# Hybrid decoder layer on one core: a second pair of input-projection blocks moves into the front stage, and the order behind it changes

**Profile.** One profiled execution on the slowest core, in us unless ns is written; L12 is line 12 of the kernel. 1 busy time (PEld: TensorE's weight loads), 2 busy tenths in 40 slices (PEclk: granted clock), 3 DMA queues, 4 the chain that ended last, 5 costly groups with the idle time before them and its releaser, 6 DMA issues.

```text
span 1753.7 us, 31024 instructions
## 1 busy us (share of the span) xinstructions
PE 1722.5 (98%) x12889; PEld 1675.5 (96%) x12889; DVE 1143.0 (65%) x1280; ACT 735.2 (42%) x1044; POOL 784.2 (45%) x536
## 2 busy tenths in 40 slices
PE   8999999998999999999999999999999999999998
PEld 7999999997999977899999999999999999999998
DVE  6931112857765567657745877888888887675844
ACT  6433333552421556612235544445444443334521
POOL 1666766231122212212134476667777636658021
PEclk9999999999999999999999999999999999999999
DMA  6543223342122532547523223233222385334032
GB/s 229 76 126 115 98 98 137 127 123 66 55 95 68 194 119 64 164 176 255 196 87 135 98 74 111 105 110 111 98 98 98 109 294 203 122 118 148 25 125 97
DMA packets 85358, 216.96 MB, mean 124 GB/s; under 512 B 14914, under 2 KB 32098, under 8 KB 84066
## 3 DMA queue, kind: packets, MB, share of 16 engines
q1 hardware_dynamic: 74562, 192.69, 32.1%
q0 software_dynamic: 3744, 13.63, 2.5%
q10 hardware_dynamic: 6912, 8.65, 1.4%
HBM read 150.56 MB, written 64.48 MB: 123 GB/s over the span
## 4 chain that ended last, share of the span: by engine, by line
PE 91%; DVE 4%; ACT 2%; DMA 1%; issue 1%; POOL 1%; SPq 0%; DVEq 0%; ACTq 0%; POOLq 0%
PE ps L1670 24%; PE ps L1113 20%; PE ps L1243 12%; PE ps L1718 10%; PE ps L1100 10%; PE ps L1702 3%; PE ps L1338 2%; PE ps L1198 1%; PE ps L1423 1%; DMA masks<-in_wb 1%; PE ps L1140 1%; PE ps L1587 1%; PE ps L1457 1%; PE ps L1444 1%; PE ps L1755 1%
## 5 line engine op out<-in xcount | busy, mean ns | idle before, releaser
L3400 POOL TENSOR_TENSOR Wl<-BIG,Wh 128x512 fp32r<-128x512 f32 x110 | 143.9, 1318 | 115.6 <-ACT Wh L2227 115.5
L3257 POOL CAST Uh<-BIG 128x1024 fp32r<-128x1024 f32 x25 | 32.8, 1311 | 276.6 <-PE ps L1100 200.1
L2581 DVE TENSOR_TENSOR BIG<-BIG,ps 128x528 f32<-128x528 f32 x50 | 35.1, 704 | 161.6 <-PE ps L1243 161.6
L3046 DVE SCALAR_TENSOR_TENSOR ps<-BIG,fpar,ps 128x1023 f32<-128x1023 f32 x84 | 108.0, 1285 | 36.1 <-ACT ps L2318 35.2
L1100 PE MATMUL ps<-Hh,Uh 128*128 128x352 f32 x384 | 127.3, 331 | 0.8 <-ACT BIG L1954 0.8
L1100 PE MATMUL ps<-Hh,Ul 128*128 128x352 f32 x384 | 123.5, 322 | 0.0
L1100 PE MATMUL ps<-Hl,Uh 128*128 128x352 f32 x384 | 123.3, 321 | 0.0
L3352 POOL TENSOR_TENSOR Ul<-BIG,Uh 128x1024 fp32r<-128x1024 f32 x15 | 36.1, 2411 | 163.5 <-ACT Uh L2187 163.5
L1670 PE MATMUL ps<-Hl,Wh 128*128 128x264 f32 x528 | 107.1, 284 | 0.0
L3035 DVE TENSOR_TENSOR BIG<-BIG,ps 128x528 f32<-128x528 f32 x110 | 77.3, 703 | 42.8 <-PE ps L1670 37.0
L1718 PE MATMUL ps<-Sl,Vh 128*128 128x264 f32 x504 | 101.9, 283 | 0.0
(11 more groups left out here) (495 smaller groups left out, 5621.0 us busy)
## 6 DMA issues: line engine op xcount, KB each, us to landing
BIG<-in_wu SPq DMA_DIRECT2D x44, 512.0 KB, 4.6
hidden<-BIG SPq DMA_DIRECT2D x22, 528.0 KB, 2.7
late_gates<-BIG SPq DMA_DIRECT2D x20, 528.0 KB, 3.0
BIG<-sums SPq DMA_DIRECT2D x12, 792.0 KB, 4.6
BIG<-in_wgl SPq DMA_DIRECT2D x9, 1024.0 KB, 5.9
BIG<-in_wd SPq DMA_DIRECT2D x6, 1536.0 KB, 9.6
H<-late_gates SPq DMA_DIRECT2D x17, 528.0 KB, 3.9
gates<-BIG ACTq DMA_DIRECT2D x48, 176.0 KB, 1.9
```

The lines of the kernel that those rows point to most:

```text
L3046: link(v.scalar_tensor_tensor(y[:, back:SEQ], x[:, 0:SEQ - back], w, y[:, back:SEQ], ALU.mult, ALU.add), v.scalar_tensor_tensor(ys[:, :, b ...
L3400: nc.gpsimd.tensor_tensor(Wl[:, b], src, Wh[:, b].bitcast(F32), ALU.subtract).then_inc(S("w_lo"), 1)
```

**Old kernel.**

| what | value |
|---|---|
| time, median of 3 runs | 1755.08 us (1754.86 to 1755.36) |
| the profiled execution: time, span | 1755.45 us, 1753.7 us |
| granted TensorE clock | 0.998 |
| busy share: TensorE, VectorE, ScalarE, GpSimd | 98%, 65%, 42%, 45% |
| chain that ended last: TensorE, VectorE, ScalarE | 91%, 4%, 2% |
| TensorE's longest idle: line 1140 (start of the kernel), line 1300 | 6.2 us for ScalarE, 5.6 us for VectorE's line 2725 |

**Reference program.**

```python
z = rmsnorm(x) @ w_in
qa, ka, va, qb, fb, ib, gb, xc, gc, xd, gl = split(z)      # ten blocks of 256, gl: 4096 gate columns
# B (HGRN2): qb = Q, fb = F, ib = I, gb = G
log_f = logaddexp(log(lb), log1p(-lb) + log_sigmoid(fb));  kb = (1 - lb) * sigmoid(-fb);  qh = silu(qb)
o, S  = gla_chunk_scan(qh, kb, ib, log_f, S0);             o_b = rmsnorm(o) * silu(gb)
# C (RG-LRU): xf = conv4(xc); r, ig = sigmoid(xf @ w_rg_a + .), sigmoid(xf @ w_rg_x + .)
a = exp(-8 r softplus(-lam));  h[t] = a h[t-1] + sqrt(1 - a*a) * ig * xf;  o_c = h * gelu(gc)
# D: o_d = ((trailing means of xd) - xd) @ w_pool * pool_scale
# A: stick-breaking attention of qa, ka, va
x += sum_n(sigmoid(gl_n) * (o_n @ w_branch[n])) @ w_out;   x += ConvFFN(x);  x += gated projection
```

**Modification.** The Q block joins V as a pair of the front stage (`Q_PAIR`, 11 pairs now) and is read back from DRAM into `QB`. `QB0` and `QB1` leave the blocks behind the stage, whose order becomes C, F, C, G, D, G. ScalarE computes the logarithm of the first half of F ahead of G's eviction and of the second root of C, into another buffer (`first_logs`); the sample rows of VectorE move ahead of G's gating. The rest adapts semaphore counts, columns of the weights and names.

```diff
-Z_COLS = (1792, 2304, 2048, 1280, 768, 1024, 1536, 256, 0, 512)
+Z_COLS = (1792, 2304, 2048, 1280, 1024, 1536, 256, 0, 512, 768)
...
-ZB = 12
+ZB = 10
 COVER = 2
-Z_PAIR = 1
-PAIRS = (4 * LATE - COVER) // 2 + 1
+V_PAIR, Q_PAIR = 1, 2
+PAIRS = (4 * LATE - COVER) // 2 + 2
...
-USERS = ("XC0", "XC1", "XD0", "XD1", "GC0", "GC1", "IB0", "IB1", "C00", "C01", "QB0", "QB1", "C10", "C11", "FB0", "FB1",
-         "D0", "D1", "GB0", "GB1")
-RING = ("XD0", "XD1", "GC0", "GC1", "IB0", "IB1", "QB0", "QB1", "FB0", "FB1", "GB0", "GB1")
+USERS = ("XC0", "XC1", "XD0", "XD1", "GC0", "GC1", "IB0", "IB1", "C00", "C01", "FB0", "FB1", "C10", "C11",
+         "GB0", "D0", "D1", "GB1")
+RING = ("XD0", "XD1", "GC0", "GC1", "IB0", "IB1", "FB0", "FB1", "GB0", "GB1")
...
+        first_logs = Z[:, GB + 1, :]
...
-                first = COVER + 2 * (c - (c > Z_PAIR))
-                src = a["wz"][18:20] if c == Z_PAIR else a["wgl"].rearrange("i v p k m -> (i v) p k m")[first:first + 2]
+                first = COVER + 2 * (c - 2 * (c > Q_PAIR))
+                src = a["wz"][16:18] if c == V_PAIR else a["wz"][18:20] if c == Q_PAIR else a["wgl"].rearrange("i v p k m -> (i v) p k m")[first:first + 2]
...
             rows_back(2, Z[:, GC:GC + 2, :], on("gw_in0"))
+            for half in range(2):
+                sp.wait_ge(*upto(f"g_stored{half}", 16 * (Q_PAIR + 1)))
+            sp.dma_start(QB, late_gates[2 * Q_PAIR:2 * Q_PAIR + 2].rearrange("i p t -> p i t")).then_inc(on("gw_first"), 16)
...
             for i in range(2):
-                block_z(f"QB{i}")
+                block_z(f"FB{i}")
             pe.wait_ge(S("cd_in"), 128)
             for g in range(2):
                 unit(f"C1{g}", wrg[1][:, g], cX[:, 1], 2)
-            for i in range(2):
-                block_z(f"FB{i}")
+            block_z("GB0")
             for i in range(2):
                 unit(f"D{i}", wpool[:, i], Z[:, XD + i], 3 + i)
...
             turned_v(0, turn[:, 0], (0, 1))
-            block_z("GB0", {0: input_turned})
-            turned_v(1, turn[:, 1], (1, 2))
-            block_z("GB1", {4: values_turned})
+            block_z("GB1", {0: input_turned, 3: lambda: turned_v(1, turn[:, 1], (1, 2)), 6: values_turned})
...
-            for i in range(2):
-                rates(i)
-                decay(i)
-                root(i)
-                gelu(i)
-                for g in range(2):
-                    z_out(("QB", "FB")[i] + str(g), (QB, FB)[i][:, g])
+            first_logs_of = FB[:, 0]
+            rates(0)
+            decay(0)
+            root(0)
+            gelu(0)
+            for g in range(2):
+                z_out(f"FB{g}", FB[:, g])
+            rates(1)
+            decay(1)
+            act.preload_act_table_set("natural_log_exp_and_others")
+            for user in ("FB0", "FB1"):
+                z_wait(user)
+            link(nc.scalar.activation(first_logs, first_logs_of, ACT.Abs))
+            link(nc.scalar.activation(first_logs, first_logs, ACT.Exp, scale=-1.0))
+            nc.scalar.activation(first_logs, first_logs, ACT.Ln, bias=1.0).then_inc(S("b_acts"), 1)
+            z_out("GB0", Z[:, GB, :])
+            root(1)
+            gelu(1)
             for i in range(2):
                 act.wait_ge(S("cd_done"), 5 + i)
-                nc.scalar.activation(spans(Z[:, XD + i, :]), slab(i), ACT.Copy, scale=pc("pool_scale", i))\
-                    .then_inc(S(f"z_free{i}"), 1)
+                nc.scalar.activation(spans(Z[:, XD + i, :]), slab(1 - i), ACT.Copy, scale=pc("pool_scale", i))\
+                    .then_inc(S(f"z_free{1 - i}"), 1)
             act.wait_ge(S("pool_read"), 2)
             turned_out(range(4))
...
             def before():
 
                 f, q, g = FB[:, 0], QB[:, 0], Z[:, GB, :]
-                act.preload_act_table_set("natural_log_exp_and_others")
-                act.wait_ge(S("d_rows"), 16)
-                for user in ("FB0", "QB0", "FB1", "QB1"):
-                    z_wait(user)
-                link(nc.scalar.activation(bE, f, ACT.Abs))
-                link(nc.scalar.activation(bE, bE, ACT.Exp, scale=-1.0))
-                nc.scalar.activation(bE, bE, ACT.Ln, bias=1.0).then_inc(S("b_acts"), 1)
-                turned_out((4, 5))
-                z_out("GB0", g)
+                act.wait_ge(*upto("gw_first", 48))
                 act.wait_ge(S("b_pre"), 1)
                 nc.scalar.activation(f, f, ACT.Sigmoid, scale=-1.0).then_inc(S("b_acts"), 1)
+                act.wait_ge(S("d_rows"), 16)
                 nc.scalar.activation(bE, q, ACT.Sigmoid).then_inc(S("b_acts"), 1)
                 z_wait("GB0")
                 nc.scalar.activation(bd_, g, ACT.Sigmoid).then_inc(S("b_acts"), 1)
                 act.preload_act_table_set("natural_log_exp_and_others")
-                turned_out((6, 7))
+                turned_out(range(4, 8))
...
                     v.tensor_tensor(QB[:, n], QB[:, n], sq, ALU.mult).then_inc(S("b_pre"), 1)
+                    if n == 0:
+                        sample_rows(0)
                     dve.wait_ge(S("b_acts"), 8 * n + 4)
...
-                    dve.sem_inc(S("b_pre"), 1)
 
                 if i == 0:
                     ones(QE)
-                    decay_logs(0, bE)
+                    decay_logs(0, first_logs)
                     decay_sums(QE)
                     gated(0, bE, bd_)
                     dve.wait_ge(S("b_acts"), 5)
                     link(v.tensor_tensor(QE, qq, bE, ALU.mult))
                     chunk_differences()
-                    sample_rows(0)
+                    dve.sem_inc(S("b_pre"), 1)
                     dve.wait_ge(S("b_acts"), 8)
                     v.tensor_tensor(bE, bE, kk, ALU.mult).then_inc(S("b_pre"), 1)
```

More of the change, by code:

```diff
@@ L134 @@
          "gc_kept0": ("pages_in3", 0), "gc_kept1": ("s0_in", 0), "a_lo": ("vt_done", 12)}
-PAGES_FROM = (48, 80, 96, 32)
-SIG_FROM = (("pages_in0", 304), ("pages_in1", 336), ("pages_in2", 352), ("pages_in3", 288),
+PAGES_FROM = (64, 96, 96, 32)
+SIG_FROM = (("pages_in0", 320), ("pages_in1", 352), ("pages_in2", 352), ("pages_in3", 288),
             ("s0_in", 64), ("cd_in", 144), ("gate_stored0", 384), ("gate_stored1", 384))
@@ L789, in _ @@
             for i in range(2):
-                sp.wait_ge(*upto(f"g_stored{i}", 16 * (Z_PAIR + 1)))
+                sp.wait_ge(*upto("gw_first", 48))
                 sp.wait_ge(S("vt_done"), 3 * i + 3)
-                sp.dma_start(turn[:, i], late_gates[2 * Z_PAIR + i]).then_inc(on("gw_first") if i else S("cd_in"), 16)
+                sp.dma_start(turn[:, i], late_gates[2 * V_PAIR + i]).then_inc(on("gw_first") if i else S("cd_in"), 16)
             for i in range(2):
@@ L838, in gate_in @@
                 n = i * LATE + u - EARLY - COVER
-                src = gates[i * EARLY + TURN_OF[u] + QKS] if u < EARLY else late_gates[n if n < 2 * Z_PAIR else n + 2]
+                src = gates[i * EARLY + TURN_OF[u] + QKS] if u < EARLY else late_gates[n if n < 2 * V_PAIR else n + 4]
                 sp.dma_start(gate_row(s), src).then_inc(S(gate_loaded(s)[0]), 16)
@@ L1275, in _ @@
             turned_v(0, turn[:, 0], (0, 1))
-            block_z("GB0", {0: input_turned})
-            turned_v(1, turn[:, 1], (1, 2))
-            block_z("GB1", {4: values_turned})
+            block_z("GB1", {0: input_turned, 3: lambda: turned_v(1, turn[:, 1], (1, 2)), 6: values_turned})
             turned_v(2, turn[:, 0], (2,))
-            pe.wait_ge(*upto("gw_first", 48))
+            pe.wait_ge(*upto("gw_first", 64))
             turned_v(3, turn[:, 1])
             for i in range(2):
-                pe.wait_ge(S(f"z_free{i}"), USERS.index(f"GB{i}") // 2 + 1)
+                pe.wait_ge(S(f"z_free{i}"), USERS.index(("D1", "GB1")[i]) // 2 + 1)
             pe.wait_ge(S("vt_free"), 12)
@@ L1850, in gelu @@
             def gelu(i):
-                act.wait_ge(*upto("gw_in0", 80))
+                act.wait_ge(*upto("gw_in0", 96))
                 nc.scalar.activation(Z[:, GC + i, :], Z[:, GC + i, :], ACT.Gelu_apprx_tanh).then_inc(S("c_gelu"), 1)
@@ L1883, in gate_sig @@
                     act.wait_ge(*upto("g_copied", 2 * c + 2))
-                if c == Z_PAIR:
+                if c in (V_PAIR, Q_PAIR):
                     act.sem_inc(on("g_sig"), 1)
@@ L3258, in split @@
                 pool.wait_ge(S("w_hi"), r_ - 1)
-                if r_ == RING.index("QB1"):
+                if r_ == RING.index("FB1"):
                     pool.wait_ge(*upto("g_stored0", 16 * PAIRS))
```

**Predicted.** VectorE and ScalarE, not TensorE, were taken to end the stretch behind the pairs: 20.6 us added ahead of it, 16 us off it, so 4.5 us slower, 1759.5 us, with 1754 to 1765 us in 8 of 10 cases.

**Effect.** About level: a run takes 0.42% more time than it did.

| | before | after |
|---|---|---|
| median | 1755.32 us (1754.86 to 1759.78, 5 runs) | 1765.11 us (1761.00 to 1765.62, 5 runs) |
| the profiled execution: time, span, granted clock | 1755.45, 1753.7 us, 0.998 | 1761.50, 1759.7 us, 0.997 |
| TensorE's idle ahead of B's transposes | 5.6 us (line 1300) | 8.0 us (line 1302) |

The ratio to before, taken over all runs, is 1.0042, 95% interval 1.0029 to 1.0055: slower (the medians alone give 1.0056). The five runs after fall in two groups, 1761.0 and 1761.5 us (the profiled one) at a mean granted clock of 0.996 and 0.997, and three at 1765.1 to 1765.6 us at 0.993; the highest run before, 1759.78 us, lies 4.4 us above the next.

What follows compares the result with a forecast made beforehand.

Steps and rivals of the forecast that it cites:

- the saving of 2.9 us on TensorE: Front stage and stretch behind it: a pair of 20.6 us added, two blocks of 23.5 us removed, by TensorE's work alone.
- The square root of C that now queues on ScalarE: Behind the pairs: C's second root, before at 41.6 us, queues behind the logarithm and G0's eviction, at some 45.5 us.
- The length of the stretch: From the pairs' end to B's first products (line 1300): 75.5 us instead of 91.5, 16 us off.
- the 58 forecast: VectorE's decay sums start near 58 us behind the pairs instead of 70.5, as a wait of 14.9 us goes.
- nothing change behind the transposes: Behind line 1300, to the kernel's end: nothing changes.
- The sample rows: VectorE, ahead of G's gating: 5.3 us, until now hidden beside an exponential, come into the stretch.
- the forecast's good case: VectorE's contended steps (sample rows, scan of C) shorten without weight splitting; the stretch falls to 68 us, the kernel near 1752 us.
- the 17.5 us forecast from the decay sums to the transposes: From the decay sums to line 1300: about 17.5 us instead of 21.0, with waits shrinking and the sample rows added.

**Why the prediction was right in direction and short in size.**

**The main cause.** The change puts a pair of 20.6 us ahead of a stretch that TensorE does not set. That stretch runs from the end of the pairs to the transposes of B's decayed keys (line 1300 before), and a serial chain of VectorE and ScalarE ends it; it shrank by 15.2 us only (91.5 to 76.3), although 23.5 us of TensorE's work left it. The pairs ended 21.6 us later, so the transposes started 6.4 us later. That is the 6 us between the two profiled executions (1761.5 against 1755.5 us); behind the transposes they take the same time within 0.4 us.

The medians lie 9.8 us apart, and the other 4 us or so go with the clock. TensorE stood idle ahead of the transposes for 8.0 us instead of 5.6, and behind such a gap the granted clock is at 0.50 (1.2 GHz): up to about 409 us in the kernel before, up to 416 in the profiled execution after, and up to 423 and 424 in the profiles of two variants of the changed kernel that ran at 1764.0 and 1764.9 us (C's second root moved; the sample rows put back). In these two the instructions from the transposes to B's first products of keys and queries took 20.3 us instead of 16.4. Three of the five runs of the changed kernel took 1765 us, so its median does too. With matmuls added in the idle stretch the clock stayed at 1.00, and the changed kernel fell from 1765.1 to 1757.9 us; the same done to the kernel before brought 1.0 us (1755.6 to 1754.6). So the later start is worth 3 to 6 of the 9.8 us between the medians, and the clock the rest: at equal clock 3.3 us remain by the medians (1757.9 against 1754.6), and 6 us lie between the two profiled executions, where the low clock costs nearly the same (2.6 us after and 2.25 before, against the same instructions at 1.00).

**What the prediction had right.**
- That the saving of 2.9 us on TensorE would not show, since VectorE and ScalarE end the stretch. GpSimd splits each block of weights in a high and a low part (a cast, then a subtraction), and one split fell on VectorE's last steps of the stretch. With that split held back and all of TensorE's work in place, the transposes moved from 76.4 to 73.6 us behind the pairs.
- The square root of C that now queues on ScalarE behind the logarithm and the eviction of G's first block: 45.5 us behind the pairs forecast, 45.2 measured (378.50 less 333.31).
- The length of the stretch, 75.5 us forecast and 76.3 measured, but partly by luck: two errors cancel. The decay sums began 56.5 us behind the pairs instead of the 58 forecast, and from there to the transposes it took 19.8 us instead of 17.5.

The profiled execution took 1761.5 us; the forecast was 1759.5.

**Terms that were mis-sized.**
- The clock was left out: the forecast had nothing change behind the transposes. The trace of before showed the price already: its granted clock is 0.50 behind the idle stretch at line 1300, and from there to the early gates it takes 8.3 us, against 6.0 with TensorE kept busy. An idle stretch that grows from 5.6 to 8.0 us should have been asked what it does to the clock. This is why the median, 1765.1 us, came out at the very end of the range of 1754 to 1765 us.
- The sample rows (eight small instructions of VectorE, which the change moves ahead of G's gating) were taken as 5.3 us, their length before. That row held a collision with GpSimd's split: one of the eight took 2.40 us, beside a subtraction that ended with it. By themselves the eight take 2.45 us. Nor were they hidden beside an exponential before, as the forecast had it: that exponential of ScalarE ended at 398.3 us, the sample rows at 401.6, so for 3.4 us the next step waited for the sample rows alone. Put back to their old place in the changed kernel they gained nothing (76.6 us instead of 76.3).
- In the forecast's good case VectorE's steps no longer met the split. For some this came true: the second scan of C fell from 4.42 to 2.36 us, and the sample rows as said. But the split moved to a place where it costs as much as it had on the sample rows: it begins when the second block of G ends, at 400.3 us, and stretches a product and the differences within the chunks from 1.26 and 1.22 us to 1.97 and 3.24. Held until they are done, it is worth 2.8 us in the trace and 1.6 to 2.0 us in the median. So it is what made the 17.5 us forecast from the decay sums to the transposes 19.8: with the split held these were 17.1.
- The pairs took 0.7 us more than their sum in the profiled execution, by a new wait of TensorE for VectorE in the last pair; in the profiles of five variants this wait was 0.36 us or less.

Even with TensorE kept busy and the split held, the change does not pay: 1755.9 us, against 1754.6 of the kernel before with TensorE kept busy and its own collision left in, measured side by side.

**What moving the root would have brought.** With C's second root put ahead of the eviction of G's first block, VectorE's product with it came 2.5 us earlier, but the next small instruction of VectorE then met another split (2.21 us instead of 0.17), and the transposes gained 0.4 us.

**What stays open.** How the 9.8 us divide is not settled closely. The trace's terms at equal clock are 5.7 us from the start of the pairs to the early gates (309.3 less 303.6, both kernels kept busy); 0.9 us of them come back in the rest of the kernel, and the pairs began 0.8 us earlier in the one profile. That gives 4.0 us for the spans; the medians say 3.3, and 2.9 when each is taken against the kernel before beside it. Likewise keeping TensorE busy is worth 2.25 us in the trace of the kernel before and 1.0 us in its median. Single profiles scatter by about 1 us in the start of the pairs alone (105.4 to 106.7 us). The kernel before has runs some 4 us above its others too (one of 5, and 5 of 44 in later measurements, at 1759.6 to 1760.9 us and a mean clock of 0.995), and none among its 12 with TensorE kept busy; that they have the same cause is not shown, since none was profiled. Why the clock recovers about 416 us in one execution and about 424 in others was not tried.

**What to carry to other kernels.**

Work moved out of a stretch gains only if the engine it leaves is the one that ends the stretch; moved in front of a chain that starts with the stretch, it is paid in full. Ask of every idle time of TensorE that a change makes longer what the granted clock does behind it: the rows that follow show that price already in the trace of before. And a row taken as a length may hold a collision: compare it with the same form elsewhere in the trace (0.28 us for one sample row, 2.4 for the one that met the split) before it goes into a sum. A collision costs only what the engine would not have waited anyway: moved to a product with a wait of 1.77 us behind it, the same split lengthened that product by 2.1 us and the chain by 0.2.

**What the runs showed of the hardware.**

- A kernel with 6.9 us of useless matmuls in a gap of 8.0 us was 7.3 us faster by the medians than the kernel with the gap: the granted clock stayed at 1.00 there, instead of falling to 0.50 for 10 us (profiled at 1761.5 us) or, in a variant, 20 us (1764.9 us).
- The runs of one program fall in two groups, about 4 us apart. Profiles of the changed kernel and of variants of it differ by as much in how long the clock stays at the lower level behind one gap: 16.4 or 20.3 us for the same instructions, 13.8 at the full clock.
- VectorE's instruction with two operands in SBUF stands while GpSimd's split (a subtraction of two tensors in SBUF) runs: 128x1024 took 3.24 us beside it and 1.22 without, 128x8 took 2.21 and 0.17. The Trainium skill, in "SBUF — State Buffer", section "SBUF: two separate sides", states that VectorE and GpSimd share one pair of ports under an exclusive lock, which such a VectorE instruction and a GpSimd instruction that reads SBUF hold for their whole length; the trace agrees, since the small instruction waits as long as the large one (2.0 us).
